# A hybrid decoder layer on eight cores: three TensorE transposes of every mixer slot become transposing DMAs, the slot is put in another order, and the mixer's weights come in nine pieces

## The chip, the cores and the metric

The kernel runs on the 8 cores of one Trainium2 chip. Each core takes one of the eight prompts (2048 tokens) and 16 of the 128 sampled tokens, and no core waits for another. The time is the device time of the slowest core in microseconds (us).

## The reference, cut to what matters

```python
h <- LN1(alpha*h + 0.5*SwiGLU_1(h))
h <- LN2(alpha*h + W_o[sig(g_a)*(A(h) W_ao) + sig(g_r)*(R(h) W_ro)])
h <- LN3(alpha*h + 0.5*SwiGLU_2(h))
# A: sliding window (128) attention, 8 query heads, 2 kv heads, head size 64
s = where(allowed, q @ k.T * 64**-0.5 + bias, -inf)
m = maximum(s.max(-1), sink)
p = exp(s - m) / (exp(s - m).sum(-1) + exp(sink - m))
o = p @ v
# R: retention, 4 heads of 128, chunks of 128 tokens, q and k rotated
scores = (q @ k.T) * dmask
o_n = scores @ v + (q * gamma**(i+1)) @ s_prev
s_next = gamma**128 * s_prev + k_tail.T @ v
r = head_group_norm(o) * silu(gr)
```

All projections (q, k, v of both mixers, `gr`, and the gates `g_a`, `g_b`) come from one matrix `w_in` of 1024 x 4864. The sampled tokens pass through the same layer with old windows and old states of their own.

## The kernel before

Everything is written by hand as five programs, one for each engine, that meet in counted semaphores. So the order of the work on each engine is the order of the code, and `sem("a_E")` and the like count how often a step has been done (the first letter is the engine that counts up: p TensorE, a ScalarE, d VectorE (DVE), g GpSimd (POOL); `ld_`, `st_` and `t_` are counted by DMAs).

A core goes through the layer in five stretches: FFN 1 (up units, then 17 down tiles of 128 tokens, `pe_down`), the mixer in 16 **slots** of 128 tokens, the **gates** (40 products of 512 or fewer tokens with `W_ao`, `W_ro` and the gate columns, `pe_gate`, mixed with `W_o` and the second norm), FFN 2, and its norm.

At each of the 17 down tiles DVE does the norm (`dve_ln`), GpSimd its power (`pool_rstd`), ScalarE casts the tile to bf16 into the one buffer `hb` (`act_hb`, which waits until the transpose before has landed), and SyncE (SP) stores the tile, transposes `hb` into `hT` by a transposing DMA and then loads the x of the tile four further on (`sp_norms`, one queue in this order). GpSimd also asks for the mixer's weights here: `w1a` (one DMA) and `w1b` (four DMAs), the f32 arrays being cast to bf16 on their way (`pool_w1`). Their room is that of the products of FFN 1 that the first down tiles read.

A slot `s` does this: scores of the window attention (`pe_scores`, four PSUM banks 0 to 3); masked copy, bias and maximum on DVE (`dve_E`: `E` takes ScalarE's copy of one half of the scores, `copy_predicated` puts the other half of the band into it); exponentials on ScalarE (`act_exp`); division by the sum (`dve_P`); the projections of retention (`pe_proj_qk` 16 matmuls, `pe_proj_vr` 16, `pe_proj_v` 8) into the same banks 0 to 3, which therefore wait for `copy_predicated` (`d_E`); rotation (`dve_rot`, two products, and two additions on GpSimd). One slot behind come the transposes of q and k (`pe_qkT`, 8, into bank 5, copied by ScalarE), of the softmax weights (`pe_PT`, 8, also bank 5, read by DVE's `dve_PT`), the state update (`pe_U`, `dve_S`), retention scores and output (`pe_rs`, `dve_scm`, `pe_ro`), its group norm (`dve_gn`, POOL's power, `dve_gn2`) and the weighted values (`pe_PV`). Two behind is the transpose of the gated output (`pe_rT`, 4, bank 4). A slot's scores need the banks of the slot before: `d_rot`, `a_vr`, `d_sgr`.

The queries and keys of the attention are made by column blocks (`pe_ct`, 8 matmuls of up to 512 tokens): five ahead of slot 0 and 20 in slots 0 to 11 (`CT_SLOT`: 2, 1, 1, 1, 2, 1, 1, 1, then 3, 3, 2, 2 of 256 or 272 tokens). In slots 12 to 15 the 16 old states of the sampled tokens are multiplied (`pe_state`, 4 matmuls each with f32 weights, four states a slot, two buffers, each loaded by SyncE when the state two before is done).

Of the kernel before, what the change touches and what calls it, by code (L numbers as in the profile page):

```python
# [10 lines left out]
F32 = mybir.dt.float32  # L11
# [12 lines left out]
NT = 17  # L24
# [136 lines left out]
def ct_bank(n):  # L161

    banks = []
    for s, x in CT_LIST[:n + 1]:
        if s is None:
            banks.append(4 + len(banks) % 2)
        else:
            first = [m for m, (ss, _) in enumerate(CT_LIST) if ss == s][0]
            banks.append(4 if (len(banks) - first) % 2 == 0 else 7)
    before = [m for m in range(n) if banks[m] == banks[n]]  # L170
    return banks[n], (before[-1] if before else None)
# [3 lines left out]
ST_SLOT = 12  # L175


def build_nc():
# [47 lines left out]
    with es:  # L226
# [61 lines left out]
        sm = P.alloc("sm", [128, 6, 8], F32)  # L288
# [221 lines left out]

        def sp_mixer(e):
            e.dma_start(out=mg[:], in_=mg_d.rearrange("p (a b) -> p a b", b=128)).then_inc(sem("ld_mg"), 16)
            for s in range(3, 16):
                sp_rot(e, s)
                if s == SMP_SLOT + 3:
# [7 lines left out]
                if s >= ST_SLOT:  # L523

                    if s == ST_SLOT:
                        for i in range(4):
                            e.wait_ge(sem("st_h%d" % i), 16 * x_total(1, i))
                    for b in range((s - ST_SLOT) * 4, (s - ST_SLOT) * 4 + 4):
                        if b >= 2:
                            e.wait_ge(sem("p_so"), b - 1)  # L530
                        e.dma_start(out=stR[b % 2][:], in_=st_in[b]).then_inc(sem("ld_st%d" % (b % 2)), 16)
# [4 lines left out]
            e.dma_start(out=sp_out, in_=Sst[:]).then_inc(sem("st_sp"), 16)  # L536

# [41 lines left out]
        def pool_prog(e):  # L579
# [14 lines left out]
            for i in range(NT):  # L594
                if i >= 10 and i < 15:
                    pool_w1(e, i - 10)
# [28 lines left out]
        def pool_w1(e, part):  # L625

            if part == 0:
                e.wait_ge(sem("p_dn"), 9)
                e.dma_start(out=w1a[:], in_=w1a_d).then_inc(sem("ld_w1a"), 16)
            else:  # L630
                a = 2 * part - 2
                e.dma_start(out=w1b[:, a:a + 2, :], in_=w1b_d[:, a:a + 2, :]).then_inc(sem("ld_w1b"), 16)
# [4 lines left out]
        def pool_mixer(e):  # L637

            for i in range(4):
                e.wait_ge(sem("st_h%d" % i), 16 * x_total(1, i))  # L640
            e.wait_ge(sem("a_hb"), NT)
            for dt in range(2):
                pool_gw(e, dt)
            for s in range(16):
                if s >= 2:
                    pool_r(e, s - 2)
                e.wait_ge(sem("d_rot"), s + 1)
                e.tensor_tensor(out=qk[s % 2][:, :, 0:64], in0=rA[:, :, 0, :], in1=rB[:, :, 1, :], op=ALU.add)
# [32 lines left out]
        def pool_gates(e):  # L681
# [4 lines left out]
            for what, i in order_gates():  # L686
                if what == "gate":
# [109 lines left out]
        def pe_ct(e, n):  # L797
# [6 lines left out]
            if before is not None:  # L804
                e.wait_ge(sem("a_ct"), before + 1)
            if s is not None:

                if bank == 4 and s >= 1:
                    e.wait_ge(sem("a_v"), s)
                    if s >= 3:  # L810
                        e.wait_ge(sem("a_rT"), s - 2)
                if bank == 7:
                    e.wait_ge(sem("t_hT"), 16 * (NT))
                    if s >= 2:
                        e.wait_ge(sem("a_on"), s - 1)
                    e.wait_ge(sem("a_smp"), 1)
# [27 lines left out]
        def pe_rT(e, k, bank):  # L844
            e.wait_ge(sem("g_r"), k + 1)
            e.wait_ge(sem("a_v"), min(k + 2, 16))
            e.wait_ge(sem("a_ct"), ct_until(min(k + 2, 15)))
            if k == 14:
                e.wait_ge(sem("a_oTs"), 1)
            if k:  # L850
                e.wait_ge(sem("a_rT"), k)
            for c in range(4):
                ins = e.transpose(out=psT16[bank][:, c * 128:(c + 1) * 128], in_=rr[k % 2][:, c * 128:(c + 1) * 128], identity=identb[:])
            ins.then_inc(sem("p_rT"), 1)

        def pe_qkT(e, k):
            e.wait_ge(sem("g_rot"), k + 1)
            e.wait_ge(sem("a_ct"), 5)
            if k:
                e.wait_ge(sem("d_PT"), k)  # L860
            if k == SMP_SLOT + 2:
                e.wait_ge(sem("a_sqT"), 1)
            for i in range(8):
                ins = e.transpose(out=psT16[5][:, i * 128:(i + 1) * 128], in_=qk[k % 2][:, i, :], identity=identb[:])
            ins.then_inc(sem("p_qkT"), 1)

        def pe_U(e, k):
            e.wait_ge(sem("a_vr"), k + 1)
            if k == 0:
                e.wait_ge(sem("t_hT"), 16 * (NT))  # L870
            else:
# [5 lines left out]
        def pe_rs(e, k):  # L877
            e.wait_ge(sem("a_qkT"), k + 1)
            e.wait_ge(sem("a_ct"), ct_until(min(k + 1, 15)))
            if k:  # L880
                e.wait_ge(sem("a_on"), k)
            else:
                e.wait_ge(sem("t_hT"), 16 * (NT))
            if k == 0:
# [850 lines left out]
```

## Time and profile before

| | |
|---|---|
| median of 3 runs | 1544.75 us (1538.54 to 1654.37) |
| the profiled execution | 1545.78 us |
| its span on the slowest core (4) | 1544.0 us, so 1.8 us lie outside the span |
| spans of the eight cores | 1520.7 to 1544.0 us |
| TensorE busy | 1426.8 us (92%) |
| VectorE, ScalarE, GpSimd busy | 674.9, 368.6, 289.2 us (44%, 24%, 19%) |
| the chain that ended last | TensorE 78%, VectorE 9%, DMA 7%, issue 3%, ScalarE 2% |

One execution was profiled, and its slowest core is read unless another is named. Times in the trace count from the start of that core's span. The shares are averages over stretches that differ: a wait is worth what it is worth in its own stretch.

### The profile page before, as it was taken

The numbers are of one execution on the slowest core, as the hardware profiler recorded it, in microseconds if no ns is written. First come the engines' busy times: TensorE is split into PE (matmuls) and PEld (weight loads), VectorE is DVE, ScalarE is ACT, GpSimd is POOL, SyncE is SP. The second block draws the span as 40 slices with busy tenths as digits, with TensorE's granted clock in tenths as the row PEclk, the third lists the DMA queues.
The fourth block names the chain that finished last, engine by engine and source line by source line (L and its number), as shares of the span: only waits on it lengthen the run. The fifth ranks groups of instructions, "written<-read, shape, count | busy, mean of one in ns | idle before, by whom it ended". The sixth has DMA issues, their size and how long they took to land.

```text
span 1544.0 us, 22607 instructions; the slowest of 8 cores (1520.7 to 1544.0 us)
## 1 busy us (share of the span) xinstructions
PE 1426.8 (92%) x8079; PEld 755.8 (49%) x8079; DVE 674.9 (44%) x1165; ACT 368.6 (24%) x891; POOL 289.2 (19%) x308
## 2 busy tenths in 40 slices
PE   5999999999998488888889999999899999999996
PEld 2655555554443144444554444664555555544442
DVE  0212221225551488877554365665322222235554
ACT  1111111111000266765443221222111111100000
POOL 2000001001120133433223322230101111001111
PEclk9999999999999799999779999999999999999998
DMA  9494335114599710000118632383555556132331
GB/s 152 69 160 63 52 52 82 55 40 121 124 167 79 183 40 6 9 20 23 45 38 152 132 103 68 112 170 90 96 99 116 117 110 125 59 124 98 109 110 55
DMA packets 79692, 140.08 MB, mean 91 GB/s; under 512 B 39352, under 2 KB 43200, under 8 KB 78784
## 3 DMA queue, kind: packets, MB, share of 16 engines
q0 software_dynamic: 16448, 54.05, 22.9%
q1 hardware_dynamic: 63136, 84.60, 20.7%
q8 instruction: 67, 1.10, 0.3%
q14 instruction: 41, 0.34, 0.1%
HBM read 154.20 MB, written 32.09 MB: 121 GB/s over the span
## 4 chain that ended last, share of the span: by engine, by line
PE 78%; DVE 9%; DMA 7%; issue 3%; ACT 2%; DVEq 0%; POOL 0%; POOLq 0%; ACTq 0%; SPq 0%
PE ps L763 40%; PE ps L782 17%; DMA hT<-hb 6%; PE ps L926 4%; PE ps L1042 4%; PE ps L1006 3%; PE ps L1011 3%; PE ps L1022 2%; PE ps L1027 1%; PE ps L818 1%; PE ps L935 1%; DMA hT<-xT 1%; DVE E L1420 1%; DVE rB L1456 1%; DVE gst L1468 1%
## 5 line engine op out<-in xcount | busy, mean ns | idle before, releaser
L763 PE MATMUL ps<-hT,wup 128*128 128x512 bf16 (+2 forms) x3520 | 620.1, 339 | 23.5 <-DMA hT<-xT 17.0
L763 PEld LDWEIGHTS ps<-hT,wup 128*128 128x128 bf16 x3520 | 345.4, 98 | 297.2 <-issue 27.6
L1378 DVE TENSOR_TENSOR actT<-sg,ps 128x512 bf16<-128x512 f32 (+2 forms) x220 | 128.4, 584 | 456.2 <-ACT sg L1163 456.0
L782 PE MATMUL ps<-wdn,actT 128*128 128x512 bf16 (+1 forms) x1496 | 323.8, 379 | 3.8 <-DVE actT L1378 2.5
L782 PEld LDWEIGHTS ps<-wdn,actT 128*128 128x128 bf16 (+1 forms) x1496 | 145.1, 97 | 182.4 <-issue 6.9
L1163 ACT ACTIVATE sg<-ps 128x512 f32<-128x512 f32 (+2 forms) x220 | 113.1, 514 | 507.1 <-PE ps L763 502.3
L577 POOL TENSOR_TENSOR mvt<-mvt,cst 128x1 f32<-128x1 f32 x51 | 58.9, 1155 | 505.7 <-DVE mvt L1396 505.7
L1389 DVE SCALAR_TENSOR_TENSOR xr<-ps,xr 128x1024 f32<-128x1024 f32 (+1 forms) x34 | 41.6, 1224 | 154.4 <-PE ps L782 120.0
L818 PE MATMUL ps<-hT,w1a 128*128 128x512 bf16 (+2 forms) x200 | 44.9, 377 | 40.7 <-ACT qaT L1180 16.4
L926 PE MATMUL ps<-w1b,hT 128*128 128x512 bf16 x256 | 67.0, 422 | 16.5 <-DVE E L1420 16.5
L679 POOL TENSOR_TENSOR mT<-ma,tb 128x512 bf16<-128x512 f32 (+2 forms) x40 | 51.2, 1283 | 107.0 <-DVE tb L1508 87.8
L1042 PE MATMUL ps<-wo,mT 128*128 128x512 bf16 (+1 forms) x272 | 63.2, 386 | 0.1
L1011 PE MATMUL ps<-hT,gw 128*128 128x512 bf16 (+2 forms) x320 | 62.4, 338 | 0.6 <-ACT tb L1249 0.6
L1006 PE MATMUL ps<-hT,gw 128*128 128x512 bf16 (+2 forms) x320 | 62.4, 338 | 0.3 <-ACT vtok L1234 0.3
L935 PE MATMUL ps<-w1b,hT 128*128 128x512 bf16 x256 | 62.1, 399 | 0.0
L1171 ACT CAST hb<-xr 128x1024 bf16<-128x1024 f32 (+1 forms) x17 | 17.8, 1044 | 176.3 <-DVE xr L1407 91.6
L1205 ACT ACTIVATE E<-E,sm 128x128 f32<-128x128 f32 x128 | 49.7, 391 | 21.2 <-DVE sm L1429 21.2
L926 PEld LDWEIGHTS ps<-w1b,hT 128*128 128x128 bf16 x256 | 26.8, 107 | 54.0 <-issue 32.2
L564 POOL DMA_DIRECT2D wup<-f1u x22 | 12.0, 558 | 219.7 <-PE ps L763 218.8
L1407 DVE SCALAR_TENSOR_TENSOR xr<-xr,mvt,lnb 128x1024 f32<-128x1024 f32 (+1 forms) x34 | 43.6, 1284 | 17.8 <-POOL mvt L577 17.8
L622 POOL TENSOR_TENSOR stS<-stS,cst 128x512 f32<-128x512 f32 x16 | 16.6, 1036 | 182.0 <-DMA stS<-st 182.0
L818 PEld LDWEIGHTS ps<-hT,w1a 128*128 128x128 bf16 x200 | 20.0, 106 | 59.9 <-issue 49.1
(176 smaller groups left out, 1279.3 us busy)
## 6 DMA issues: line engine op xcount, KB each, us to landing
wup<-f1u POOLq DMA_DIRECT2D x22, 512.0 KB, 8.0
wup<-f2u POOLq DMA_DIRECT2D x22, 512.0 KB, 6.6
xr<-xp SPq DMA_DIRECT2D x16, 512.0 KB, 4.4
res<-xr SPq DMA_DIRECT2D x16, 512.0 KB, 3.0
xm<-res SPq DMA_DIRECT2D x16, 512.0 KB, 4.0
res<-xm SPq DMA_DIRECT2D x16, 512.0 KB, 2.8
xr<-res SPq DMA_DIRECT2D x16, 512.0 KB, 3.8
yp<-xr SPq DMA_DIRECT2D x16, 512.0 KB, 2.6
```

The source lines that it names most:

```text
L577: e.tensor_tensor(out=mvt[:, 3:4], in0=mvt[:, 2:3], in1=cst[:, C_MH:C_MH + 1], op=ALU.pow).then_inc(sem("g_rstd"), 1)
L679: e.tensor_tensor(out=mT[g][:, dt, 0:n], in0=ma[v % 2][:, 0:n], in1=tb[v % 2][:, 0:n], op=ALU.add).then_inc(sem("g_m"), 1)
L763: ins = e.matmul(ps[:, b + half, 0:n], lhsT=wup[(j + 2) % 6][:, kc, half, :], rhs=hT[g][:, kc, :], start=(kc == 0), stop=(kc == 7))
L782: ins = e.matmul(ps[0:n, 2 * (i % 3) + dh, :], lhsT=actT[g][:, j, lc:lc + n], rhs=wdn[:, j, dh * 512:(dh + 1) * 512], start=(j == 0), stop ...
L818: ins = e.matmul(ps[:, bank, 0:w], lhsT=w1a[:, kc, c * 128:(c + 1) * 128], rhs=hT[g][:, kc, :], start=(kc == 0), stop=(kc == 7))
L926: ins = e.matmul(ps[:, b, :], lhsT=hT[g][:, kc, lc:lc + 128], rhs=w1b[:, kc, 128 + b * 512:640 + b * 512], start=(kc == 0), stop=(kc == 7))
L935: ins = e.matmul(ps[:, 2 + b, :], lhsT=hT[g][:, kc, lc:lc + 128], rhs=w1b[:, kc, 1152 + b * 512:1664 + b * 512], start=(kc == 0), stop=(kc ...
L1006: ins = e.matmul(ps[:, 0, 0:n], lhsT=gw[dt][:, kc, :], rhs=hT[g][:, kc, :], start=(kc == 0), stop=(kc == 7))
L1011: ins = e.matmul(ps[:, 1, 0:n], lhsT=gw[dt][:, 8 + kc, :], rhs=hT[g][:, kc, :], start=(kc == 0), stop=(kc == 7))
L1042: ins = e.matmul(ps[0:n, 4 + dh, :], lhsT=mT[g][:, kc, lc:lc + n], rhs=wo[:, kc, dh * 512:(dh + 1) * 512], start=(kc == 0), stop=(kc == 7))
L1163: e.activation(out=sg[u % 3][:, 0:n], in_=ps[:, 2 * pair_of(f, u), 0:n], func=AF.Silu).then_inc(sem("a_silu"), 1)
L1378: e.tensor_tensor(out=actT[g][:, j, :], in0=sg[u % 3][:, 0:n], in1=ps[:, 2 * pair_of(f, u) + 1, 0:n], op=ALU.mult).then_inc(sem("d_act"), 1)
```

## The change

- The transposes of q and k, of the softmax weights and of the gated output leave TensorE: SyncE issues a transposing DMA for each (`sp_qkT`, `sp_PT`, `sp_rT`), SBUF to SBUF, bf16, into `qkT`, the new tile `PT`, and `rT`. ScalarE's copies `act_qkT` and `act_rT` go. Banks 4 and 5 are now free for the column blocks, which alternate between them.
- TensorE's slot: scores, column blocks, `pe_PV` of two slots back, `pe_proj_vr` (now 8 matmuls), `pe_U`, `pe_rs`, `pe_proj_qk`, `pe_proj_gr` (the other 8), `pe_ro`, `pe_proj_v`.
- DVE's slot: the end of the group norm two slots back, the reciprocal of the slot before (`dve_rec`), the masked copy and maximum of this slot, only then the division of the slot before (`dve_P`), `dve_scm`, `dve_rot`, `dve_sgr`, `dve_S`, `dve_PT`, `dve_stats`. The small tile `sm` is doubled.
- The old states move to slots 8 to 15, two a slot.
- `w1a` is asked for at the sixth down tile and `w1b` in eight pieces at the seventh to fifteenth; the first two of the eight gate weights go from ahead of slot 0 to slots 2 and 4.

```diff
 SMP_SLOT = 0
-ST_SLOT = 12
+ST_SLOT = 8
...
+        def sp_qkT(e, k):
+            e.wait_ge(sem("g_rot"), k + 1)
+            if k:
+                e.wait_ge(sem("p_ro"), k)
+            e.dma_start_transpose(out=qkT[:], in_=qk[k % 2][:].rearrange("p a b -> p (a b)")).then_inc(sem("t_qk"), 16)
+        def sp_rT(e, k):
+            e.wait_ge(sem("g_r"), k + 1)
+            e.dma_start_transpose(out=rT[:, :, k * 128:(k + 1) * 128], in_=rr[k % 2][:]).then_inc(sem("t_r"), 16)
+        def sp_PT(e, k):
+            e.wait_ge(sem("d_P"), k + 1)
+            if k:
+                e.wait_ge(sem("d_PT"), k)
+            e.dma_start_transpose(out=PT[:], in_=Pb[:].rearrange("p a b -> p (a b)")).then_inc(sem("t_PT"), 16)
...
             for i in range(NT):
-                if i >= 10 and i < 15:
-                    pool_w1(e, i - 10)
+                if 5 <= i < 15 and i != 8:
+                    pool_w1(e, i)
                 pool_rstd(e, ln_no(0, i))
...
         def pool_mixer(e):
...
-            for dt in range(2):
-                pool_gw(e, dt)
             for s in range(16):
...
+                if s in (2, 4):
+                    pool_gw(e, s // 2 - 1)
...
         def pe_rs(e, k):
-            e.wait_ge(sem("a_qkT"), k + 1)
+            e.wait_ge(sem("t_qk"), 16 * (k + 1))
...
         def act_exp(e, s):
...
-                if h == 4 and s >= 2:
-                    act_rT(e, s - 2, 4)
+                if h == 7:
+                    act_tg(e, s)
```

GpSimd's program at the norm of FFN 1 (`mvt` is `pool_rstd`, one for each down tile). Before:

```order
L577 TENSOR_TENSOR mvt_71<-mvt_71,cst_63 128x1 x10
L629 DMA w1a_97<-w1a 128x5120
L577 TENSOR_TENSOR mvt_71<-mvt_71,cst_63 128x1
L632 DMA w1b_98<-w1b 128x4352
L577 TENSOR_TENSOR mvt_71<-mvt_71,cst_63 128x1
```

Of the changed kernel:

```order
L600 TENSOR_TENSOR mvt_71<-mvt_71,cst_63 128x1 x5
L652 DMA w1a_97<-w1a 128x5120
L600 TENSOR_TENSOR mvt_71<-mvt_71,cst_63 128x1
L657 DMA w1b_98<-w1b 128x2176
L600 TENSOR_TENSOR mvt_71<-mvt_71,cst_63 128x1
```

The weights start five tiles earlier, and a piece of `w1b` between two tiles is half as large.

TensorE's program of slot 7, from its scores (`kaT,qaT`) on. Before:

```order
L840 MATMUL ps<-kaT_101,qaT_103 128x256 x8
L864 MATMUL ps<-identb_64,qk_108 128x128 x8
L818 MATMUL ps<-hT_45,w1a_97 128x512 x8
L926 MATMUL ps<-w1b_98,hT_44 128x512 x16
L853 MATMUL ps<-identb_64,rr_124 128x128 x4
L874 MATMUL ps<-vrb_111,qk_108 128x128 x4
L887 MATMUL ps<-qkT_110 128x128 x4
L904 MATMUL ps<-identb_64,Pb_116 128x128 x8
L935 MATMUL ps<-w1b_98,hT_44 128x512 x16
```

Of the changed kernel:

```order
L875 MATMUL ps<-kaT_101,qaT_103 128x256 x8
L853 MATMUL ps<-hT_45,w1a_97 128x512 x8
L914 MATMUL ps<-PTm_117,vtok_114 64x512
L916 MATMUL ps<-PTm_117,vtok_115 64x512
L914 MATMUL ps<-PTm_117,vtok_114 64x512
L916 MATMUL ps<-PTm_117,vtok_115 64x512
L927 MATMUL ps<-w1b_98,hT_44 128x512 x8
L885 MATMUL ps<-vrb_111,qk_108 128x128 x4
L895 MATMUL ps<-qkT_110 128x128 x4
L934 MATMUL ps<-w1b_98,hT_44 128x512 x16
L941 MATMUL ps<-w1b_98,hT_44 128x512 x8
```

Between the masked copy, which frees the banks, and the end of the q and k projection (L926, L934) stood 16 matmuls; now 8 of the value projection, `pe_U` and `pe_rs` stand ahead of them.

DVE's program of slot 6 from the maximum (`TENSOR_REDUCE`) on. Before:

```order
L1424 TENSOR_REDUCE sm_75<-E_106 128x8
...
L1455 TENSOR_TENSOR rA_104<-ps,rot_134 128x1024
L1456 TENSOR_TENSOR rB_105<-ps,rot_134 128x1024
L1435 TENSOR_TENSOR scm_118<-ps,mg_131 128x512
L1445 TENSOR_TENSOR Sst_127<-Sg_128,ps 128x512
L1461 TENSOR_TENSOR PTm_117<-ps,trib_65 128x1024
L1462 TENSOR_TENSOR PTm_117<-ps,trib_65 128x1024
L1496 SCALAR_TENSOR_TENSOR sgr_120<-tg_119,ps 128x512
L1468 BN_STATS gst_72<-ps 128x6 x4
...
L1490 TENSOR_TENSOR Pb_116<-E_106,sm_75 128x1024
```

Of the changed kernel:

```order
L1411 TENSOR_REDUCE sm_75<-E_106 128x8
...
L1483 TENSOR_TENSOR Pb_116<-E_107,sm_75 128x1024
L1422 TENSOR_TENSOR scm_119<-ps,mg_131 128x512
L1442 TENSOR_TENSOR rA_104<-ps,rot_134 128x1024
L1443 TENSOR_TENSOR rB_105<-ps,rot_134 128x1024
L1488 SCALAR_TENSOR_TENSOR sgr_120<-sgr_120,ps 128x512
L1432 TENSOR_TENSOR Sst_127<-Sg_128,ps 128x512
L1449 TENSOR_TENSOR PTm_117<-PT_118,trib_65 128x1024
L1450 TENSOR_TENSOR PTm_117<-PT_118,trib_65 128x1024
L1455 BN_STATS gst_72<-ps 128x6 x4
```

The division stands between the maximum and the rotation, and the products that free the scores' banks (`sgr`) stand ahead of the state and the masked weights.

## Rows read from the trace of the kernel before

**Rows 1.** The scores' weight loads (L840) on cores 1 and 4

```profile
L840 PEld LDWEIGHTS ps<-kaT,qaT x128: 92/93/96, 516.8 to 765.9; 64*128 64x128 bf16 x128
...
L840 PEld LDWEIGHTS ps<-kaT,qaT x128: 92/93/96, 537.6 to 786.6; 64*128 64x128 bf16 x128
```

**Rows 2.** The stretches view, core 4: the mixer's slots

```profile
538.00:811.00 273.00, 231.30 (x1650) 133.59 (x1648) 196.38 (x403) 165.19 (x523) 95.57 (x77) 0.91 0.10 27
```

**Rows 3.** PE's timeline between FFN 1 and slot 0

```profile
505.03 5.72 PE L818 MATMUL ps<-hT,w1a 128*128 128x512 bf16 x16 [10.64 <-DVE xr L1389]
527.11 3.20 PE L818 MATMUL ps<-hT,w1a 128*128 128x512 bf16 x8 [16.36 <-ACT qaT L1180]
...
537.62 0.40 PE L840 MATMUL ps<-kaT,qaT 64*128 64x128 bf16 x8 [1.04 <-ACT kaT L1182]
```

**Rows 4.** GpSimd's timeline: asking for weights; DMA issues (count, KB, landing)

```profile
432.83 0.58 POOL L629 DMA_DIRECT2D w1a<-w1a  x1
...
470.85 0.58 POOL L632 DMA_DIRECT2D w1b<-w1b  x1
...
w1b<-w1b POOLq DMA_DIRECT2D x4, 1088.0 KB, 27.8
```

**Rows 5.** SyncE's queue; landing of the transposes at 435.5, 447.7, of all

```profile
435.53 3.65 SPq L492 DMA_TRANSPOSE hT<-hb  x1
...
471.06 0.34 SPq L443 DMA_DIRECT2D xr<-xp  x1
...
DMA to landing us min/median/max: 11.0/11.0/11.0
...
DMA to landing us min/median/max: 49.4/49.4/49.4
...
DMA to landing us min/median/max: 2.2/3.3/49.4
```

**Rows 6.** The stretches view: DMA share under LN1 alone, then with weights

```profile
340.00:430.00 90.00, 88.65 (x407) 39.45 (x406) 49.23 (x65) 10.42 (x10) 13.12 (x9) 1.00 0.49 120
440.00:500.00 60.00, 54.39 (x252) 24.46 (x250) 19.10 (x26) 2.09 (x2) 7.99 (x8) 0.99 1.12 114
```

**Rows 7.** DVE's timeline of slot 6, from its masked copy to the next

```profile
627.35 1.28 DVE L1420 COPY_PREDICATED E<-pmask,ps 128x1024 f32<-128x1024 int32 x1
...
632.57 1.22 DVE L1455 TENSOR_TENSOR rA<-ps,rot 128x1024 f32<-128x1024 f32 x1 [0.66 <-PE ps L926]
...
641.27 1.28 DVE L1420 COPY_PREDICATED E<-pmask,ps 128x1024 f32<-128x1024 int32 x1
```

**Rows 8.** Where slots 1, 8, 12 and the gates begin

```profile
552.61 1.21 DVE E L1420
...
655.18 1.28 DVE L1420 COPY_PREDICATED E<-pmask,ps 128x1024 f32<-128x1024 int32 x1
...
722.47 1.28 DVE L1420 COPY_PREDICATED E<-pmask,ps 128x1024 f32<-128x1024 int32 x1
...
811.18 1.89 PE L1006 MATMUL ps<-hT,gw 128*128 128x512 bf16 x8 [0.33 <-ACT vtok L1234]
```

**Rows 9.** PE's timeline in the slots: gaps, and what runs after them

```profile
597.53 3.08 PE L818 MATMUL ps<-hT,w1a 128*128 128x512 bf16 x8 [2.13 <-ACT on L1218]
...
628.78 3.61 PE L926 MATMUL ps<-w1b,hT 128*128 128x512 bf16 x16 [1.35 <-DVE E L1420]
...
657.17 1.03 PE L818 MATMUL ps<-hT,w1a 128*128 128x256 bf16 x8 [2.73 <-ACT on L1218]
...
723.90 5.30 PE L926 MATMUL ps<-w1b,hT 128*128 128x512 bf16 x16 [2.21 <-DVE E L1420]
...
733.06 1.02 PE L989 MATMUL ps<-qkT,stR 128*128 128x1 f32 x8 [2.19 <-DMA stR<-st]
```

**Rows 10.** GpSimd's timeline of slot 6: the second rotary addition

```profile
636.30 1.28 POOL L649 TENSOR_TENSOR qk<-rA,rB 128x512 bf16<-128x512 f32 x1
```

**Rows 11.** The store of Sst (L536), issued while gate weights load

```profile
DMA to landing us min/median/max: 10.3/10.3/10.3
```

More of the change, by code:

```diff
@@ L161, in ct_bank @@
 def ct_bank(n):
[L163 to L171, printed above, removed]
+    return 4 + n % 2, (n - 2 if n >= 2 else None)
 SMP_SLOT = 0
-ST_SLOT = 12
+ST_SLOT = 8
 def build_nc():
@@ L522, in sp_mixer @@
                         e.dma_start(out=vscr[:, h, :], in_=smp[h * 32:h * 32 + NS, 2, :]).then_inc(sem("st_vscr"), 16)
[L523 to L531, printed above, removed]
+                if s == ST_SLOT - 1:
+                    for i in range(4):
+                        e.wait_ge(sem("st_h%d" % i), 16 * x_total(1, i))
+                if ST_SLOT - 1 <= s < ST_SLOT + 7:
+                    for b in range((s + 1 - ST_SLOT) * 2, (s + 1 - ST_SLOT) * 2 + 2):
+                        sp_old_state(e, b)
+            sp_qkT(e, 15)
+            sp_PT(e, 15)
+            sp_rT(e, 14)
             e.wait_ge(sem("a_kvo"), 1)
@@ L659, in pool_mixer, with pool_Sg @@
                     e.tensor_tensor(out=qk32[:, :, 64:128], in0=rsA[:, :, 1, :], in1=rsB[:, :, 0, :], op=ALU.add).then_inc(sem("g_srot"), 1)
+            pool_gn(e, 14)
+            pool_Sg(e, 14)
+        def pool_Sg(e, k):
+            e.wait_ge(sem("d_S"), k + 1)
+            e.tensor_tensor(out=Sg[:], in0=Sst[:], in1=cst[:, C_GC:C_GC + 4].unsqueeze(2).to_broadcast([128, 4, 128]),
+                            op=ALU.mult).then_inc(sem("g_Sg"), 1)
         def pool_gn(e, k):
@@ L805, in pe_ct @@
                 e.wait_ge(sem("a_ct"), before + 1)
+            e.wait_ge(sem("t_hT"), 16 * (max(DOWN.index(t) for t in TILES_OF[g]) + 1))
             if s is not None:
@@ L809, in pe_ct @@
                     e.wait_ge(sem("a_v"), s)
[L810 to L816, printed above, removed]
+                if bank == 5 and s > SMP_SLOT + 2:
+                    e.wait_ge(sem("a_sqT"), 1)
             for kc in range(8):
@@ L842, in pe_scores @@
             ins.then_inc(sem("p_sc"), 1)
[L844 to L865, printed above, removed]
         def pe_U(e, k):
             e.wait_ge(sem("a_vr"), k + 1)
-            if k == 0:
-                e.wait_ge(sem("t_hT"), 16 * (NT))
-            else:
+            e.wait_ge(sem("g_rot"), k + 1)
+            if k:
                 e.wait_ge(sem("a_oa"), k)
@@ L917, in pe_PV, with pe_proj_vr @@
             ins.then_inc(sem("p_PV"), 1)
+        def pe_proj_vr(e, s):
+            g, lc = place(s)
+            e.wait_ge(sem("d_E"), s + 1)
+            e.wait_ge(sem("t_hT"), 16 * (DOWN.index(s) + 1))
+            if s == 0:
+                e.wait_ge(sem("ld_w1b"), 128)
+            for kc in range(8):
+                ins = e.matmul(ps[:, 2, :], lhsT=hT[g][:, kc, lc:lc + 128], rhs=w1b[:, kc, 1152:1664], start=(kc == 0), stop=(kc == 7))
+            ins.then_inc(sem("p_vr"), 1)
         def pe_proj_qk(e, s):
             g, lc = place(s)
-            e.wait_ge(sem("d_E"), s + 1)
-            if s == 0:
-                e.wait_ge(sem("ld_w1b"), 64)
             for b in range(2):
@@ L928, in pe_proj_qk, with pe_proj_gr @@
             ins.then_inc(sem("p_qk"), 1)
-        def pe_proj_vr(e, s):
+        def pe_proj_gr(e, s):
             g, lc = place(s)
-            for b in (1, 0):
-                for kc in range(8):
-                    ins = e.matmul(ps[:, 2 + b, :], lhsT=hT[g][:, kc, lc:lc + 128], rhs=w1b[:, kc, 1152 + b * 512:1664 + b * 512],
-                                   start=(kc == 0), stop=(kc == 7))
-                ins.then_inc(sem("p_vrg"), 1)
+            for kc in range(8):
+                ins = e.matmul(ps[:, 3, :], lhsT=hT[g][:, kc, lc:lc + 128], rhs=w1b[:, kc, 1664:2176], start=(kc == 0), stop=(kc == 7))
+            ins.then_inc(sem("p_gr"), 1)
         def pe_proj_v(e, s):
@@ L1117, in pe_prog @@
                 pe_proj_v(e, s)
-                if s >= 1:
-                    pe_PV(e, s - 1)
                 if s == SMP_SLOT + 2:
@@ L1125, in pe_prog @@
                     if i == 0:
-                        pe_qkT(e, 15)
+                        pe_PV(e, 14)
                     if i == 1:
@@ L1277, in act_prog @@
                 act_E(e, s)
+                for _ in CT_SLOT[s]:
+                    act_ct(e, nct)
+                    nct += 1
                 if s >= 2:
@@ L1468, in dve_gn @@
                 own.done(e.bn_stats(out=gst[:, h, :], in_=ps[:, 7, h * 128:(h + 1) * 128]))
+        def dve_gn(e, k, own):
+            mv = gmv[k % 2]
             own.wait()
@@ L1612, in dve_prog @@
                     dve_sampled_dot(e, own)
+            dve_gn(e, 14, own)
+            dve_rec(e, 15, own)
+            dve_P(e, 15)
+            dve_gn2(e, 14)
             late = None
@@ L1624, in dve_prog @@
                         dve_PT(e, 15)
+                        dve_stats(e, 15, own)
                         dve_gn(e, 15, own)
```

233 lines of the change are left out of this document (114 added, 119 removed).

## The prediction

> **What bounds the kernel now.** First the stretches: TensorE is 92% busy over the whole, but in the mixer's 273 us only 231 us, at a granted clock of 0.91 and with the DMA engines at a share of 0.10 [rows 2]. So the mixer and the way into it are where this change can act; the stretches behind it are left as they are. Then the way in. The scores of slot 0 begin at 537.6 us on core 4, the slowest, and at 516.8 on core 1 [rows 1], though both run the same program: 21 us of difference that no instruction explains. On core 4 TensorE stood idle for 10.6 and 16.4 us there, first for the norm of the fifteenth tile, then for a ScalarE that sat behind its casts [rows 3]. The releaser behind both is one transposing DMA: issued at 447.7, it took 49.4 us to land, where one of 435.5 took 11.0 and the median of all 34 is 3.3 [rows 5]. The x of a later tile, next on SyncE's queue, was asked for only at 471.06 [rows 5]. What stood in its way: `w1a` was asked for at 432.8, the last of `w1b` at 470.9, the four of `w1b` landing 27.8 us after their issue [rows 4], and the DMA share is 1.12 between 440 and 500 us where the norm alone makes 0.49 [rows 6]. Third the slots. In slot 6 DVE waits 0.66 us for TensorE in a slot of 13.92 [rows 7]: DVE is the bound, with 13.26 us of work of its own. Slots 1 to 7 take 102.6 us, 8 to 11 take 67.3 (16.8 each), 12 to 15 take 88.7 (22.2 each) [rows 8]. In the last four TensorE waits for old states (2.19 us) and for DVE, and works at half clock after it [rows 9].
>
> **The sum** is made against the profiled execution, 1545.8 us, one above the median, and along its slowest core, 4.
>
> **The way in.** Without the stall the down tiles end at 494.4 (505.0 less the 10.6 of idle time), the five column blocks (0.22 us a matmul of 512 columns, 8.6 us) and the sampled projections (some 3) follow, and the scores would stand at about 506.5: 31 us earlier than on core 4. The weights now start at the sixth tile, about five tiles of 9.5 us earlier, thus at 385, and half as much is asked for between two tiles. The eight slices of `w1b`, from 442 (9.5 after `w1a`) to about 499 (470.9 + 27.8), took some 7 us each; at that same rate, one every 9.5 us, each is through before the next, and the last, asked for at 471 as before, is in by 480, under the last down tiles. The cover is TensorE's own 9.5 us a tile; what is not covered is a cast that waits for a transpose: a cycle of 1 us of cast and the landing, which must stay under 9.5. At 3.3 it does, at 11.0 it doesn't. I take a landing in between, since a piece is less than half of `w1a` in whose traffic the 11.0 was measured, and leave 5 us of the stall: **-26** (bounds -31 and, if the 11.0 holds, -11). All cores gain, the quick ones less; the slowest core's gain counts, since the stall is what set it apart.
>
> **Slots 1 to 7.** DVE keeps its instructions; 20 transposes (1.1 us) leave TensorE and 1.6 us of copies leave ScalarE, neither the bound. What counts is when the q and k projection ends. TensorE starts 1.43 us after the masked copy begins, and the rotation began 5.22 us after it [rows 7, 9]. Now 8 matmuls of 512 columns (1.73, half of the 16 in [rows 9]) and 8 short ones (0.40 [rows 3]) stand ahead: 7.35. DVE was through at 4.56 and now has the division (as many elements as the rotation's product, 1.2) and `scm` (half, 0.6) ahead: 6.35. It waits 1.0 in place of 0.66: 14.3 us a slot, 100.1 for seven; slot 4, which waited 2.13 us for the norm's output before its second column block [rows 9], loses that wait, since the block has bank 5. The three transposes lie beside this: rotation ends at 9.65, GpSimd adds twice (1.28 each [rows 10]) until 12.3, a landing of 3.3 gives 15.6, and `pe_rs` of the next slot needs it at 14.3 + 1.43 + 1.73 + 0.2 = 17.7. **Slack 2.1 us.** The softmax weights leave at 5.8, with the gated output's transpose just ahead of them in the queue, and land at 9 to 10; DVE wants them at 10.9 (two products of 0.6 after the rotation): slack 1 or more.
>
> Two things use the cover up. The first two gate weights (768 KB each) now come at the start of slots 2 and 4, with the transposes of those slots. By the 11.0 of [rows 5] a transpose would be 11.0 - 3.3 - 2.1 = 5.6 late, by the 3.3 it would not be late at all; both start together and the gate weight is smaller, so I take 2 each: **+4** (0 to 11). Here two rules of the Trainium skill can be weighed. "DMA: Bandwidth & Descriptors", Rules for kernel authors, says that DMAs of all engines run on the same 16 engines and interleave; by fair interleaving a transpose would take about twice its 3.3 us, thus 1.2 us late, and the sum would be 1.6 us lower. The 11.0 and the 49.4 of [rows 5] speak against fair shares. "Advanced Engine Details and Errata", X-Bar Transpose, says that transposing DMAs on TRN2 are as fast as regular ones; the median of 3.3 us agrees when little else is in flight, the 49.4 shows that the rule alone can't be counted on.
>
> The other is the clock. TensorE's gap ahead of the masked copy was 1.35 us [rows 9]; now it has nothing between `pe_PV` and the copy's end at 15.7, about 2.1 us. After a gap of 2.13 the next 8 matmuls took 3.08 us and not 1.73, after 2.21 the next 16 took 5.30 and not 3.61; after one of 2.73 nothing was slow [rows 9]. The projection is on DVE's path, so each such loss (1.3 to 2.8, I take 2) lengthens the slot. Six slots have one block, and I take half of them with a little more: **+6.6** (0 to 15). Together: 100.1 - 102.6 + 4 + 6.6 = **+8.1**.
>
> **Slots 8 to 11.** One old state (1.0 us [rows 9]) stands ahead of the q and k projection and one ahead of the gate projection: rotation 1.0 later, and the tanh, ready at 11.8 (the rotation's start, another state, 1.73 of gate projection and 0.9 for the tanh itself), keeps DVE 1.1 more after the rotation: 16.4, against 16.8. Its two gaps near 2.1 may cost 2: **0** (-2 to +6).
>
> **Slots 12 to 15.** The same 16.4, and as no column block fills the gap (some 3 us), the clock falls: 18.6. Of slot 15 only 15.3 count, since the gates need its last projection and not its norm. 3 x 18.6 + 15.3 = 71.1 against 88.7: **-17.6** (full clock -25; 20 us each, -13). The DMA wait of 2.19 goes with it, since each state is loaded half a slot or more ahead.
>
> **Gates.** 24 transposes fewer, **-1.3**. The last softmax weights are transposed while six gate weights load; the store of `Sst` took 10.3 us there [rows 11]. DVE wants them after three gates of 24 matmuls, 15.6 us. Hidden.
>
> Sum: -26 + 8.1 + 0 - 17.6 - 1.3 = -36.8; 1545.8 - 36.8 = 1509.0, and 1 less for the median: **1508 us**.
>
> **The rivals.**
> 1. *The stall moves instead of going.* Every transpose among the pieces lands in 11.0, a cast cycle of 12.1 us against 9.5 puts the norm 2.6 us a tile behind for nine tiles, and the way in gives 11: 1523. For it: the 11.0 was measured behind a single transfer. Against: half the bytes per tile. 0.20.
> 2. *Slower: the transposes are late in every slot.* If a transpose lands in 11.0 us inside the slots too (three of them, rotary tables, states on one queue), `pe_rs` comes 5.6 late in 15 slots: +84, 1590. It decides from 2.1 + 3.3 + 37/15 = 7.9 us of landing on. For it: nothing in the slots of before transposes by DMA. Against: the share of 0.10 there. 0.10.
> 3. *All covers hold.* No loss of clock in the slots and the gate weights hidden: 4 + 6.6 + 7 less: 1490. 0.20.
> 4. *The order doesn't do what it says*: the old states or the moved division bring a wait that fills slots 12 to 15 again (22 us): 1526. 0.07.
> The forecast has the rest, 0.43.
>
> **How the numbers follow.** The forecast's own spread is 1500 to 1517. Cases 1, 3 and 4 lie inside 1484 to 1535; the unknown costs (way in -31 to -11, clock 0 to +15) add little at the low end, since 1484 has them all, and to 1540 at the high end. With case 2 outside, 1484 to 1540 holds 8 in 10. A measurement of this kernel tells about 2% from no change, 1514 and 1576. Faster: three quarters of the forecast, case 3, and a little of 1: 0.54. Slower: case 2 and a little, 0.10. Same: 0.36.
>
> **What would show it.** The scores of slot 0 near 511 us on all cores, with few transposes above 9 us; slots 1 to 7 of 14.3, some of 16; DVE waiting about 1 us for the q and k projection and not for the transposed weights; slots 8 to 11 near 16.4, 12 to 15 near 18.6 with half clock ahead of the projection; gates without waits. It is wrong if `pe_rs` waits for its transpose by microseconds outside slots 2 and 4, or if a weight piece still holds a transpose for tens of microseconds.

## The result: half of the forecast gain

The changed kernel takes 1525.18 us (median; 1523.97 to 1527.32), the kernel before 1543.48 in the same rounds: a ratio of 0.988, 95% interval 0.9856 to 0.9905. The forecast was 1508, its range 1484 to 1540. The time is inside the range and the sign is right, but it is 17 us above the forecast: 18 us of gain where 37 were forecast. The likeliest outcome, a gain of more than 2% (0.54), did not come; the 1.2% lie within the 2% that the forecast called the same (0.36). In some executions the cores of one die run at a lower granted clock and the time is some per cent longer; the ratios, and the times of experiments 4 to 7 unless a text says otherwise, are without these. The profiled execution of the changed kernel takes 1526.24 us (span 1524.7 on core 0, the slowest), against 1545.8 (1544.0 on core 4) before.

**The way in.** The scores' weight loads of core 0 and, under them, the landings of the transposes of `hb` and of the eight pieces of `w1b`:

```profile
L875 PEld LDWEIGHTS ps<-kaT,qaT x128: 92/93/96, 507.7 to 772.3; 64*128 64x128 bf16 x128
...
DMA to landing us min/median/max: 2.2/3.8/11.2
...
DMA to landing us min/median/max: 6.6/8.3/9.5
```

Slot 0 begins at 507.7 us, and on all cores between 505.6 and 507.9, where it began at 516.8 to 537.6 [rows 1]. The longest landing of a transpose is 11.2 us, not 49.4 [rows 5], and a piece lands in 8.3 us in the median, not 27.8 [rows 4]. That is 29.9 us less on the slowest core.

**The slots.** The stretches view of core 0 from the scores of slot 0 to the gates (length, busy time of PE, PEld, DVE, ACT and POOL, granted clock, DMA share), then the masked copies that open slots 1, 8 and 12, and the first gate:

```profile
507.70:793.50 285.80, 221.37 (x1356) 119.07 (x1357) 219.04 (x393) 145.96 (x494) 91.39 (x78) 0.89 0.31 60
```

```profile
522.90 1.27 DVE L1404 COPY_PREDICATED E<-pmask,ps 128x1024 f32<-128x1024 int32 x1
...
647.93 1.27 DVE L1404 COPY_PREDICATED E<-pmask,ps 128x1024 f32<-128x1024 int32 x1
...
717.68 1.28 DVE L1404 COPY_PREDICATED E<-pmask,ps 128x1024 f32<-128x1024 int32 x1
...
793.51 1.89 PE L1007 MATMUL ps<-hT,gw 128*128 128x512 bf16 x8 [0.94 <-ACT vtok L1224]
```

The mixer takes 285.8 us where it took 273 [rows 2] (275.2 to 285.8 over the eight cores, 265.0 to 273.9 before): TensorE does 10 us less (221.4 for 231.3) and DVE 23 us more (219.0 for 196.4) in 13 us more. Slots 1 to 7 take 125.0 us (102.6 before [rows 8]), 8 to 11 take 69.8 (67.3), 12 to the gates 75.8 (88.7). With -29.9 for the way in and -1.4 for slot 0 and all behind the gates, -29.9 + 22.4 + 2.5 - 12.9 - 1.4 is the span's -19.3. **All of the gain, and 10 us more, came ahead of the slots; the slots as a whole lost 12 us.**

Slot 6 on DVE, from masked copy to masked copy (start, duration, idle time before it and what ended it), as in [rows 7]; then GpSimd's operations in it, as in [rows 10]:

```profile
613.61 1.27 DVE L1404 COPY_PREDICATED E<-pmask,ps 128x1024 f32<-128x1024 int32 x1
614.77 0.70 DVE L1470 SCALAR_TENSOR_TENSOR gmv<-gmv 128x4 f32<-128x4 f32 x1
...
618.03 0.65 DVE L1413 TENSOR_TENSOR sm<-sm,sinkb 128x8 f32<-128x8 f32 x1
...
622.76 1.23 DVE L1442 TENSOR_TENSOR rA<-ps,rot 128x1024 f32<-128x1024 f32 x1 [1.94 <-PE ps L934]
...
626.37 0.84 DVE L1449 TENSOR_TENSOR PTm<-PT,trib 128x1024 bf16<-128x1024 bf16 x1
627.13 1.76 DVE L1450 TENSOR_TENSOR PTm<-PT,trib 128x1024 bf16<-128x1024 bf16 x1
...
630.77 1.27 DVE L1404 COPY_PREDICATED E<-pmask,ps 128x1024 f32<-128x1024 int32 x1
```

```profile
614.41 1.04 POOL L693 TENSOR_TENSOR Sg<-Sst,cst 128x512 f32<-128x512 f32 x1
617.39 1.27 POOL L706 TENSOR_TENSOR rr<-on,sgr 128x512 bf16<-128x512 f32 x1 [1.94 <-ACT on L1202]
625.38 1.27 POOL L681 TENSOR_TENSOR qk<-rA,rB 128x512 bf16<-128x512 f32 x1 [6.72 <-DVE rB L1443]
626.62 1.72 POOL L682 TENSOR_TENSOR qk<-rA,rB 128x512 bf16<-128x512 f32 x1
```

The slot has 17.16 us. Its head, to the rotation, is 9.15, where the prediction had 7.35. Its tail is 8.0 where 14.3 - 7.35 = 6.95 was expected. The four DVE operations shown besides the copies and the rotation are long (two tiny ones of 0.70 and 0.65, and the masked products of 0.84 and 1.76), and all four end with or about 0.55 us after the end of a GpSimd operation: 615.47 beside 615.45, 618.68 beside 618.66, 627.21 behind 626.65, 628.89 behind 628.34. So each looks as if it had waited for that one. Between them the first product seems to hold up the second addition, 1.72 us in place of 1.27.

The masked products are not that long everywhere. In slots 8 to 15, on every core, where they start later and meet only the second addition, the pair takes 1.93 us and not 2.6; in slot 11:

```profile
713.94 1.26 DVE L1449 TENSOR_TENSOR PTm<-PT,trib 128x1024 bf16<-128x1024 bf16 x1
715.12 0.68 DVE L1450 TENSOR_TENSOR PTm<-PT,trib 128x1024 bf16<-128x1024 bf16 x1
```

Against the 1.36 of before that is 1.25 us more in each of slots 1 to 7 and 0.57 in each of slots 8 to 15.

TensorE in slots 6, 4 and 12 (start, duration, gap before it), the answer to [rows 9]:

```profile
615.13 2.76 PE L927 MATMUL ps<-w1b,hT 128*128 128x512 bf16 x8 [2.43 <-DVE E L1404]
...
618.53 4.05 PE L934 MATMUL ps<-w1b,hT 128*128 128x512 bf16 x16
...
581.27 0.38 PE L895 MATMUL ps<-qkT 128*128 128x128 bf16 x4 [4.44 <-DMA qkT<-qk]
581.49 5.30 PE L934 MATMUL ps<-w1b,hT 128*128 128x512 bf16 x16
...
719.29 3.57 PE L927 MATMUL ps<-w1b,hT 128*128 128x512 bf16 x8 [2.52 <-DVE E L1404]
...
725.19 5.30 PE L934 MATMUL ps<-w1b,hT 128*128 128x512 bf16 x16
```

A row of eight matmuls of 512 columns is 1.89 us long at full clock (2.76 and 3.57 here), one of sixteen 3.62. In slots 2, 3, 5, 6 and 7 the gap ahead of L927 is 2.27 to 2.88 us and the row 2.52 to 3.57. In slot 4 TensorE stands still 4.44 us for a transposing DMA, beside the second gate weight: that DMA landed in 10.1 us, the longest of 16, whose median is 3.1.

So three theories, one for each loss: **(a)** the gap halves TensorE's clock ahead of the projection DVE waits for; **(b)** DVE's operations with both inputs in SBUF stand still beside GpSimd's; **(c)** the gate weight delays slot 4's transpose.

### The profile page after: what moved, and what is told of

It is laid out like the page before. It is cut to its first block, busy times and chain, and to the rows that moved or that the text cites. A ratio compares the mean times of both kernels' runs of the same rounds, so it can differ in the third digit from the quotient of the medians.

```text
span 1524.7 us, 21933 instructions; the slowest of 8 cores (1511.6 to 1524.7 us)
## 1 busy us (share of the span) xinstructions
PE 1410.4 (93%) x7759; PEld 738.6 (48%) x7759; DVE 702.4 (46%) x1165; ACT 347.9 (23%) x859; POOL 288.3 (19%) x312
## 4 chain that ended last, share of the span: by engine, by line
PE 85%; DVE 9%; issue 2%; DMA 2%; ACT 1%; POOL 0%; DVEq 0%; POOLq 0%; ACTq 0%; SPq 0%
PE ps L802 40%; PE ps L821 21%; PE ps L1043 4%; PE ps L934 4%; PE ps L927 3%; PE ps L1007 3%; PE ps L1012 3%; PE ps L1023 2%; PE ps L1028 1%; DVE E L1404 1%; PE ps L991 1%; DMA hT<-xT 1%; DVE PTm L1450 1%; PE ps L941 1%; DVE PTm L1449 1%
## 5 line engine op out<-in xcount | busy, mean ns | idle before, releaser
L927 PE MATMUL ps<-w1b,hT 128*128 128x512 bf16 x128 | 44.9, 514 | 33.7 <-DVE E L1404 33.7
L934 PE MATMUL ps<-w1b,hT 128*128 128x512 bf16 x256 | 65.0, 412 | 0.0
L1496 DVE SCALAR_TENSOR_TENSOR ma<-ta,ps 128x512 f32<-128x512 f32 (+2 forms) x40 | 23.3, 582 | 52.9 <-PE ps L1023 33.2
L681 POOL TENSOR_TENSOR qk<-rA,rB 128x512 bf16<-128x512 f32 x16 | 20.3, 1270 | 141.0 <-DVE rB L1443 141.0
L1376 DVE BATCH_NORM_STATS2 stt<-xr 128x6 f32<-128x512 f32 (+1 forms) x68 | 43.7, 684 | 3.5
```

Source lines behind the costliest of these rows:

```text
L927: ins = e.matmul(ps[:, 2, :], lhsT=hT[g][:, kc, lc:lc + 128], rhs=w1b[:, kc, 1152:1664], start=(kc == 0), stop=(kc == 7))
L934: ins = e.matmul(ps[:, b, :], lhsT=hT[g][:, kc, lc:lc + 128], rhs=w1b[:, kc, 128 + b * 512:640 + b * 512], start=(kc == 0), stop=(kc == 7))
```

## The experiments

**1. The weight pieces alone** in the kernel before:

```diff
-                if i >= 10 and i < 15:
-                    pool_w1(e, i - 10)
+                if 5 <= i < 15 and i != 8:
+                    pool_w1(e, i)
```

> The kernel before with the mixer's weights in nine pieces (w1a after the fifth tile's down-projection, w1b one chunk at a time), and nothing else of the change. Theory: the whole gain of the changed kernel lies in the way into the mixer (scores of slot 0 at 505.6 us instead of 516.8 to 538.6), and the slots gave none. Then scores of slot 0 start at 505 to 510 us, the 16 slots take the 265 to 274 us that they took before, and the time is 1512 to 1518 us, 7 to 13 us better than the changed kernel. Rival: the slots of the changed kernel carry part of the gain too (they are shorter where the old states load); then the pieces alone give 1526 us or more.

1512.91 us, ratio 0.9804 (0.9774 to 0.9835). The scores' weight loads and the first gate on core 0:

```profile
L842 PEld LDWEIGHTS ps<-kaT,qaT x128: 92/93/96, 507.2 to 756.2; 64*128 64x128 bf16 x128
...
776.87 1.46 PE L1008 MATMUL ps<-hT,gw 128*128 128x512 bf16 x6 [0.33 <-ACT vtok L1236]
```

The same way in, and a mixer of 269.7 us instead of 285.8 (263.6 to 270.2 over the cores). One part of the change does better by itself than the whole: 12 us. The edit makes the pieces smaller and asks for them earlier, and no run separates the two.

**2. The weights as before** in the changed kernel (the reverse edit):

> The changed kernel with the weights loaded as before (w1a after the ninth tile, w1b in four pieces of two chunks). Theory: the stall of 20 to 30 us ahead of slot 0 is back and the slots stay as long as in the changed kernel: 1550 to 1556 us, slower than the kernel before by 6 to 12 us. Rival: the new slots are worth something by themselves and the time is 1533 to 1543 us.

1556.3 us, ratio 1.0087 (1.0053 to 1.012): slower than before, just above what was expected. Scores of core 0 and the landings of the transposes:

```profile
L873 PEld LDWEIGHTS ps<-kaT,qaT x128: 92/93/96, 539.9 to 794.9; 64*128 64x128 bf16 x128
...
DMA to landing us min/median/max: 2.2/3.4/38.1
```

The stall is the weights' doing (a landing of 38.1 us is back, and 32 us with it), and the new slots alone are a loss.

**3. The gap filled**:

```diff
+                if s >= 3:
+                    pe_fill(e, s)
                 pe_proj_vr(e, s)
...
+            for kc in range(8):
+                e.matmul(ps[:, 5, :], lhsT=identb[:], rhs=hT[0][:, kc, :], start=True, stop=True)
```

> The changed kernel with eight matmuls of 512 columns more in each of the slots 3 to 15, on the weight-free inputs identb and hT[0] into a bank of PSUM that nobody reads, just ahead of the value and retention projection (L927), where TensorE stands idle 2.0 to 2.9 us for DVE's masked copy. Their results are never used. Theory: that idle time is what halves TensorE's clock for the projections behind it (L927 at 2.76 us instead of 1.73, the first part of L934 with it), so with the gap filled L927 takes 1.73 us, L934 3.5, a slot shortens by 1.4 to 1.8 us and the kernel by 15 to 22 us: 1503 to 1510 us. Rival: VectorE's chain ends the slot whatever TensorE's clock, or the clock does not follow this gap: 1524 to 1528 us.

1508.63 us, ratio 0.9777 (0.9747 to 0.9807). TensorE and then DVE on core 0, slots 6 and 7:

```profile
623.35 1.90 PE L924 MATMUL ps<-hT,identb 128*128 128x512 bf16 x8
625.85 1.89 PE L933 MATMUL ps<-w1b,hT 128*128 128x512 bf16 x8 [0.59 <-DVE E L1412]
...
628.21 3.62 PE L940 MATMUL ps<-w1b,hT 128*128 128x512 bf16 x16
```

```profile
632.00 1.22 DVE L1450 TENSOR_TENSOR rA<-ps,rot 128x1024 f32<-128x1024 f32 x1 [0.46 <-PE ps L940]
```

Eight matmuls a slot whose result nobody reads make the kernel 17 us faster. The projections are at 1.89 and 3.62 again, DVE's wait falls from 1.94 to 0.46, slots 6 and 7 from 17.2 to 15.7, and the mixer's granted clock rises from 0.89 to 0.95. Theory (a) holds, in the size it was given (15 to 22 us).

**4. The gate weights ahead of slot 0**, as before the change:

```diff
+            for dt in range(2):
+                pool_gw(e, dt)
             for s in range(16):
...
-                if s in (2, 4):
-                    pool_gw(e, s // 2 - 1)
```

> The changed kernel with the two first gate weights (1.5 MB each) asked for ahead of slot 0, as before, and not in slots 2 and 4. Theory: the 4.44 us wait of slot 4 for the transposing DMA of q and k (landing 10.1 us beside the second gate weight) is gone, slot 4 falls from 21.8 to about 17.2 us, and nothing takes its place: 1519 to 1522 us. Rival: the same wait moves into slots 0 to 3, or those that had none, and the time stays at 1523 to 1527 us.

1517.9 us (1519.08 over all six executions), ratio 0.9842 (0.9804 to 0.9879). The landings of q and k's transposes, core 0:

```profile
DMA to landing us min/median/max: 3.0/3.1/3.5
```

None of these transposes is late, and slot 4 takes 15.7 us on every core instead of 21.8 on core 0 (18.7 to 22.3 over the cores). The interval overlaps that of the changed kernel (0.9856 to 0.9905), so the times alone decide nothing, but 6 us in that one slot are plain in the trace. Theory (c) holds.

**5. DVE's statistics ahead of the masked products**:

```diff
-                    dve_PT(e, s - 1)
                     dve_stats(e, s - 1, own)
+                    dve_PT(e, s - 1)
```

> The changed kernel with DVE's statistics of the retention output (four BATCH_NORM_STATS, 0.88 us) ahead of its two masked-weight products instead of behind them. Theory: the two products (0.84 and 1.76 us instead of the 0.68 of before) are long because both of their inputs now lie in SBUF and they stand still while GpSimd's rotary additions run beside them (each product ends about 0.55 us after one of the additions). Started 0.88 us later they meet only the second addition: together 1.9 to 2.1 us instead of 2.6, 0.5 to 0.7 us a slot, 1515 to 1519 us. Rival: the longer products are the price of the PT in SBUF itself, whatever runs beside: they keep 2.6 us together and the time stays at 1523 to 1527 us.

On the first chip two cores of one die entered slot 0 28 us late and the times spread too far for a ratio (1539.04 us over all executions against 1560.77 for the kernel before), so it was run again:

> The kernel with the statistics ahead of the masked products once more, on another chip. By the slots of its undisturbed cores (0.8 to 1.5 us shorter, spans 1498 to 1506 us): 1506 to 1512 us.

1512.25 us, ratio 0.9783 (0.9745 to 0.9821). DVE, then GpSimd, core 1:

```profile
618.01 0.88 DVE L1455 BATCH_NORM_STATS2 gst<-ps 128x6 f32<-128x128 f32 x4
618.82 1.26 DVE L1449 TENSOR_TENSOR PTm<-PT,trib 128x1024 bf16<-128x1024 bf16 x1
620.00 0.68 DVE L1450 TENSOR_TENSOR PTm<-PT,trib 128x1024 bf16<-128x1024 bf16 x1
```

```profile
617.03 1.27 POOL L681 TENSOR_TENSOR qk<-rA,rB 128x512 bf16<-128x512 f32 x1 [5.24 <-DVE rB L1443]
618.26 1.26 POOL L682 TENSOR_TENSOR qk<-rA,rB 128x512 bf16<-128x512 f32 x1
```

The statistics read PSUM and run beside an addition at their 0.88. The first product starts beside the second addition (which ends at 619.52) and ends 0.56 us behind it; the second meets nothing and takes 0.68, as before the change, with its input still in SBUF. In slots 8 to 15 the pair now starts behind both additions and takes 0.67 and 0.68. So SBUF alone does not make the products long, the neighbour is needed: theory (b) against its rival. The pair takes 1.9 us, as expected; the tail is 0.85 us shorter, and some slots won the clock besides, so the kernel is 2 us or more better than I expected from the pair alone (1515 to 1519).

**6. The softmax weights through TensorE and PSUM again**, one transposing DMA undone (with the waits that belong to it):

```diff
-            e.wait_ge(sem("t_PT"), 16 * (k + 1))
+            e.wait_ge(sem("p_PT"), k + 1)
+            pt = psT16[5].rearrange("p (h q) -> p h q", q=128)
...
                     pe_ro(e, s - 1)
+                    pe_PT(e, s - 1)
```

> The changed kernel with one of its three transposes undone: the softmax weights go through TensorE again (eight transposes into bank 5 of PSUM, behind the retention output L903/L905), and DVE's masked products read PSUM; SyncE has one transposing DMA a slot less. Theory: the products fall from 2.6 to 1.36 us together, the next masked copy comes 1.2 us earlier, and with it the idle time ahead of L927 falls from 2.3 to about 1.1 us, so that in part of the slots the clock stays whole too: 1.2 to 2.7 us a slot, 1486 to 1508 us. Rival: the products are not what ends the slot, or TensorE's 0.5 us of transposes and its wait for DVE's division take the place: 1520 to 1530 us.

On the same first chip 1550.0 us over all executions against 1560.77 (ratio 0.9803, 0.9708 to 0.9899), and again:

> The kernel with the softmax weights through TensorE and PSUM once more, on another chip: in the first trial two cores of a die came to slot 0 28 us behind the others, and the times spread too far. By the slots of its undisturbed cores (13 slots shorter by 0.9 to 2.8 us, slots 12 to 15 not shorter): 1505 to 1512 us.

1514.49 us, ratio 0.9805 (0.9764 to 0.9846), from three executions of 1509.27 (the profiled one), 1514.49 and 1519.8. DVE and TensorE, core 5, slot 7:

```profile
625.47 0.69 DVE L1461 TENSOR_TENSOR PTm<-ps,trib 128x1024 bf16<-128x1024 bf16 x1
626.07 0.68 DVE L1462 TENSOR_TENSOR PTm<-ps,trib 128x1024 bf16<-128x1024 bf16 x1
```

```profile
615.70 1.89 PE L935 MATMUL ps<-w1b,hT 128*128 128x512 bf16 x8 [2.05 <-DVE E L1415]
```

The products are at 0.68 beside the same additions: (b) again. Slots 5 to 7 take 14.4 to 16.1 us over the cores, slots 12 to 14 still 17.2 to 20.6. The kernel's time missed the 1486 to 1508 by 6 us, and my 1505 to 1512 by 2: less of the clock came back than I had counted, and from slot 8 on the products had only 0.57 us to give. Here a gap of 2.05 us left the clock whole; on core 1, in the same slot and behind the same gap, the eight matmuls took 2.83 us and not 1.89.

**7. The parts together.**

> Three of the trials together: the changed kernel with the softmax weights through TensorE and PSUM again, the two gate weights ahead of slot 0, and the filling matmuls (unused results) in slots 3 to 7 and 10 to 15, eight where a slot has none or one unit of the content projection, four where it has two. If the three losses are separate they add: from the filled kernel's 1508.6 us, 5 to 6 us for slot 4 and 1.25 us in each of 13 slots (16 us): 1484 to 1491 us. Rival: once the clock is whole, another engine than VectorE ends the slot (ScalarE's exponentials, TensorE), and the masked products' 1.25 us give nothing: 1500 to 1504 us.

1496.95 us, ratio 0.9682 (0.9645 to 0.9718).

> The same, but with the transposing DMA of the softmax weights kept and DVE's statistics put ahead of its masked products instead. If the losses add: 1508.6 less 5 to 6 us (slot 4) less 0.85 us in each of 13 slots (11 us): 1490 to 1494 us, 4 to 6 us above the version through PSUM. Rival: as there, 1500 to 1504 us.

1499.42 us, ratio 0.9708 (0.9685 to 0.9731). Both beat the kernel before, the changed one and every single part, and both miss the sum by 5 to 6 us; the two can't be told apart. Masked copies and the rotation of DVE in the first of them, core 4, slots 6 and 7; then TensorE on the same core, a column block of slot 3 and the fill of slot 6:

```profile
599.95 1.28 DVE L1421 COPY_PREDICATED E<-pmask,ps 128x1024 f32<-128x1024 int32 x1
...
615.61 1.29 DVE L1421 COPY_PREDICATED E<-pmask,ps 128x1024 f32<-128x1024 int32 x1
...
623.29 1.23 DVE L1459 TENSOR_TENSOR rA<-ps,rot 128x1024 f32<-128x1024 f32 x1 [0.45 <-PE ps L946]
...
630.06 1.29 DVE L1421 COPY_PREDICATED E<-pmask,ps 128x1024 f32<-128x1024 int32 x1
```

```profile
550.85 0.41 PE L992 MATMUL ps<-cst,qk 128*128 128x128 f32 x2 [2.15 <-DVE PTm L1468]
...
551.87 3.04 PE L850 MATMUL ps<-hT,w1a 128*128 128x512 bf16 x8
...
601.15 1.89 PE L930 MATMUL ps<-hT,identb 128*128 128x512 bf16 x8 [0.39 <-ACT qaT L1187]
602.88 1.89 PE L939 MATMUL ps<-w1b,hT 128*128 128x512 bf16 x8
```

From scores to gates it takes 251.9 us on this core (264.3 in the filled kernel; 250.2 and 266.6 on core 0): 12 to 16 of the 22 forecast. Slot 4 gave its 6, slots 5, 7 and 12 to 14 gave 1.0 to 1.5, slots 10 and 11 gave 0.3, slots 6 and 8 nothing. Slot 15 lost 0.7 to 0.8. Three things account for most of what is missing. The forecast counted 1.25 us for the masked products in 13 slots, but in eight of them (8 to 15) they cost only 0.57: 5 us too much. Slot 3 got longer, 16.0 to 17.6 us over the cores where the filled kernel has 15.7: TensorE waits 2.15 us for DVE's masked products, which now share bank 5 with its own work, and the column block behind that wait runs at half clock (3.04 us). And the fill is no longer in a gap: in slot 6 the projection behind it starts at 602.88, where the masked copy was done at 601.23; these 1.65 us are what DVE then waits for the next projection (1.67). It does so in slots 10 and 11 too, by 0.7. There TensorE ends the slot, as the rival said, but in slot 6, by this reading, only because of the useless work. In slot 8, which has no fill, three column blocks keep TensorE busy up to the projection (16.8 us). No run takes the fill out of these slots again, so its cost there is read from the trace and not shown. On core 4 the gates then took 221.3 us at a granted clock of 0.98, where they take 217.7 at 1.00 on core 0 of the changed kernel; why was not tried.

## Why the prediction was half right

- **What bounds the kernel, and the stall.** Right: undoing the weight schedule alone brings the stall back, doing it alone gives 0.9804. Whether its smaller pieces or its earlier start did it stays open.
- **The way in, -26.** Measured -29.9, near the bound of -31. The 11.0 us landing did recur beside `w1a` (up to 11.2), but beside the smaller pieces it stayed at 5.9 to 9.8, only once above the 8.5 that a 9.5 us tile leaves beside a cast of 1 us, and TensorE had no wait in the last 114 us of the down tiles. Rival 1 (the stall moves) is out; its sum was off too, since nine tiles of 2.6 us would leave 8 of the 31 us and not 11.
- **Slots 1 to 7, +8.1: the term that failed.** Measured +22.4 on core 0 (118.8 to 125.0 us over the cores for the 110.7 of the forecast). The base of 14.3 us a slot was right as a chain: with the three losses out, slots 5 and 7 take 14.4 to 14.5. Its parts, on core 0:
  - *Masked products: not in the sum, and the largest part.* I took them at 0.6 each from the products before, which read PSUM, though the change moves that input into SBUF: 1.25 us a slot, some 9 of the 14 us missing here, and part of the clock's gap below. "SBUF — State Buffer", Who interferes with whom, in the Trainium skill says that a DVE instruction with two SBUF inputs contends with a GpSimd instruction that reads SBUF, that the later one blocks until the first is through, and that a DVE instruction with at most one SBUF input does not contend. The trace agrees with both: the pair took 2.6 us with two inputs in SBUF, and the same products from PSUM take 0.68 each beside the same additions.
  - *Clock, +6.6.* Mis-sized by 2 us: about 8.7. The mechanism and the place were as told, a gap "about 2.1" ahead of the projection, but the gaps were 2.3 to 2.9, since the copy itself came late, and six of seven slots ran a projection at half clock, where I had half of those with one block. The filled run gives back 1.5 us in each of slots 3, 6 and 7 and 2.7 in slot 5; slot 2, which has no fill, took 17.7 us here and 16.2 on four other cores.
  - *Gate weights, +4.* Both were costed at 2; slot 2's cost no wait, slot 4's 4.44 and the clock behind it: 6 by experiment 4.
- **Slots 8 to 11, 0.** Measured +2.5, inside -2 to +6 (+1.2 on most cores).
- **Slots 12 to 15, -17.6.** Measured -12.9; the 2.19 us DMA wait is gone as said, but slot 12 takes 21.5 us on core 0 and not 18.6, since there the value projection ran at half clock too (3.57 us); and slot 15, counted at 15.3, took 17.35. The bound for full clock, 16.4 a slot, is what the filled combination shows: 16.5, 15.9, 16.2.
- **Gates, -1.3.** With slot 0, -1.4.
- **Rival 2** (transposes late in every slot) is out: medians of 3.1 to 3.2 us. Rival 3 needed no lost clock and no late transpose; it took a filler and two undone edits, and then the time was 1497, near its 1490. The change's own time stands at rival 1's and 4's figures (1523, 1526), yet by neither's mechanism. That the time lies in the range is due to the range's width (1484 to 1540) and not to the slots having been foreseen: they lost 21 us more than their terms, and the way in gave 4 more than its own.

Fair interleaving, as weighed ahead, does not fit: the slot 4 transpose of 256 KB took 10.1 us beside a gate weight, three times its 3.1, where two fair shares would have doubled it. Slot 2's transpose landed in 3.1 us beside the other gate weight. What differs is the order in which the two were issued (SyncE, then GpSimd, core 0):

```profile
535.97 1.25 SPq L508 DMA_TRANSPOSE qkT<-qk  x1
...
570.89 1.23 SPq L508 DMA_TRANSPOSE qkT<-qk  x1
```

```profile
537.05 0.60 POOL L660 DMA_DIRECT2D gw<-wg  x1
...
570.71 0.64 POOL L660 DMA_DIRECT2D gw<-wg  x1
```

On all eight cores slot 2's transpose went out 1.1 us ahead of the gate weight and landed in 3.1 to 3.4 us, slot 4's 0.2 us behind it and landed in 8.5 to 10.6. No run changes the order alone, so that it is the cause is argued and not shown.

## What to carry to other kernels

An operation's duration can hang on where its operands lie and on what runs beside it: when a change moves an input from PSUM to SBUF, look at what GpSimd runs beside it and cost the wait, or move one of the two by an instruction. Before moving work past a gap of TensorE, ask how long the gap becomes; matmuls without use in it can pay for themselves, but look again once the gap has closed, since then they only stand in the way. And take a change apart: here the weight schedule alone was worth more than the whole.

## What I had not expected of the hardware

- Two tiny DVE operations (4 and 8 columns, 0.17 us before) took 0.70 and 0.65 us in every slot, ending with a GpSimd operation of 128x512; in most slots DVE's later wait for TensorE hid them.
- The wait goes both ways: a GpSimd addition behind a DVE product took 1.72 us instead of 1.27.
- The same gap of TensorE, 2.05 us in slot 7, cost the clock on some cores and not on others in one and the same execution (experiment 6: eight matmuls in 1.89 us on core 5, 2.83 on core 1).
- A transpose issued 0.2 us behind a 768 KB load landed in 8.5 to 10.6 us, one issued 1.1 us ahead of such a load in 3.1 to 3.4.
